# Padded V products in the short tiles, regrouped cell blocks and meta products, and a store on another queue, in an encoder block with neighbourhood attention

### What does this kernel compute?

```python
def mixer_layer(x, ...):                      # d = 1024, 16 heads of 64, 16 meta tokens before each sequence
    h = rms_norm(x, norm_g)
    u, g_pool, q, k, v, g_na = split(h @ w_in)          # six times 1024 columns
    pool_out = pool_mixer(u, w_pool, pool_scale) * silu(g_pool)      # centred means over 2/4/8/16 tokens
    na_out = neighborhood_attention(q, k, v, rpb, meta_bias) * silu(g_na)
    return x + concatenate([pool_out, na_out], axis=-1) @ w_out

# attention: the tokens form a grid 64 wide; each query sees 8 rows x 16 columns of keys, and the 16 meta keys
s_grid = q . k * 64**-0.5 + bias[rows, cols];  s_meta = q . k_meta * 64**-0.5 + meta_bias
p = softmax(concatenate([s_meta, s_grid]));    out = p_meta @ v_meta + p_grid @ v_grid
# then a final RMS norm; inputs x (8, 2048, 1024) and (4, 8192, 1024)
```

### What was edited?

V and meta products of the short tiles take 128 query columns in place of 64 (the buffers PM and PT are set to zero once, at the start of stage 2). The block order of the second head group is turned by one, so that the single-cell blocks of both head groups are issued in a row. Both meta products of the next tile are issued in the last step of a tile. The store of u is issued from ScalarE's queue, right behind its copy.

```diff
+                for i in range(2):
+                    S.op('vector', lambda e, i=i: e.memset(PM[i][:], 0.0), writes=[('PM', i, g) for g in range(2)])
+                    S.op('gpsimd', lambda e, i=i: e.memset(PT[i][:], 0.0), writes=[('PT', i, b) for b in range(4)])
...
@@ p2_zmm
-                            late.append(lambda: S.op('sync', lambda e: e.dma_start(out=u_d[r:r + 128, :], in_=Us[us][:]),
-                                                     reads=[('Us', us)], writes=[('u_d', c * 4 + j)], dma=('sU', us)))
+                            S.op('scalar', lambda e: e.dma_start(out=u_d[r:r + 128, :], in_=Us[us][:]),
+                                 reads=[('Us', us)], writes=[('u_d', c * 4 + j)], dma=('sU', us))
@@ unit_blocks
+                        if G == 1 and two:
+                            out = out[-1:] + out[:-1]
@@ p2_pvmeta
-                        banks[4 + par][0:n, 0:260], PM[t % 2][:, G, s, 0:n], VMb[:, G, par, :, :].rearrange('p a b -> p (a b)'),
+                        banks[4 + par][:, 0:260], PM[t % 2][:, G, s, :], VMb[:, G, par, :, :].rearrange('p a b -> p (a b)'),
@@ p2_pv
-                            banks[4 + par][0:n, jj * 65:(jj + 1) * 65], PT[ps][0:nk, bi, par * 4 + jj, 0:n],
+                            banks[4 + par][:, jj * 65:(jj + 1) * 65], PT[ps][0:nk, bi, par * 4 + jj, :],
@@ unit_step
-                    if s == 3 and G == 1 and b >= nb - 2 and t + 1 < NTL:
-                        p2_meta(t + 1, b - nb + 2)
+                    if s == 3 and G == 1 and b == nb - 1 and t + 1 < NTL:
+                        for g in range(2):
+                            p2_meta(t + 1, g)
```

### What does the profiler show before the change?

One profiled execution on the slowest core, in us unless ns is written; L12 is line 12 of the kernel. 1 busy time (PEld: TensorE's weight loads), 2 busy tenths in 40 slices (PEclk: granted clock), 3 DMA queues, 4 the chain that ended last, 5 costly groups with the idle time before them and its releaser, 6 DMA issues.

```text
span 1799.1 us, 39823 instructions; the slowest of 8 cores (1787.5 to 1799.1 us)
## 1 busy us (share of the span) xinstructions
PE 1711.1 (95%) x14216; PEld 891.3 (50%) x14216; DVE 998.5 (55%) x1893; ACT 823.5 (46%) x1231; POOL 107.7 (6%) x185
## 2 busy tenths in 40 slices
PE   4799999999999999998999999999999999999998
PEld 1344544444455554554555555444444444444443
DVE  2354534442465675665677775555665566546654
ACT  2346676331366764676666772332332233332332
POOL 1011021111000000000000010000000000000000
PEclk9899999999999999999999999999999999999999
DMA  9579788654545575576534457443144313441321
GB/s 264 199 222 282 230 238 247 196 160 153 161 124 154 147 201 143 143 182 163 128 115 125 149 159 252 170 170 121 58 162 170 146 56 139 170 158 65 118 94 59
DMA packets 111303, 287.64 MB, mean 160 GB/s; under 512 B 11203, under 2 KB 33219, under 8 KB 102535
## 3 DMA queue, kind: packets, MB, share of 16 engines
q1 hardware_dynamic: 66743, 169.45, 29.1%
q0 software_dynamic: 35152, 92.51, 18.4%
q10 hardware_dynamic: 9216, 23.14, 4.4%
HBM read 205.91 MB, written 100.90 MB: 171 GB/s over the span
## 4 chain that ended last, share of the span: by engine, by line
PE 85%; DMA 5%; ACT 3%; issue 3%; DVE 2%; SPq 1%; ACTq 0%; DVEq 0%; POOL 0%; POOLq 0%
PE bankpair L426 18%; PE bankpair L577 9%; PE bankpair L368 9%; PE bankpair L395 9%; PE bankpair L864 9%; PE bankpair L609 9%; PE bankpair L883 7%; PE bankpair L989 4%; PE bankpair L958 4%; DMA u_s<-sb_Us 2%; ACT sb_PT L964 2%; PE bankpair L556 1%; PE bankpair L977 1%; PE bankpair L356 1%; PE bankpair L401 1%
## 5 line engine op out<-in xcount | busy, mean ns | idle before, releaser
L964 ACT ACTIVATE sb_PT<-bankpair 128x1024 bf16<-128x1024 f32 (+1 forms) x368 | 318.6, 922 | 168.8 <-PE bankpair L958 83.1
L426 PE MATMUL bankpair<-sb_Wo,sb_MIX 128*128 128x512 bf16 x1536 | 333.5, 379 | 0.0
L970 DVE TENSOR_TENSOR sb_PT<-sb_PT,sb_FT 128x1024 bf16<-128x1024 bf16 (+1 forms) x264 | 175.2, 667 | 119.3 <-ACT sb_PT L964 117.7
L426 PEld LDWEIGHTS bankpair<-sb_Wo,sb_MIX 128*128 128x128 bf16 x1536 | 149.8, 98 | 178.4
L883 PE MATMUL bankpair<-sb_Wz,sb_HT 128*128 128x512 bf16 x768 | 201.8, 386 | 12.7 <-ACT sb_Us L215 10.7
L577 PE MATMUL bankpair<-sb_HT,sb_Wk 128*128 128x512 bf16 (+1 forms) x832 | 192.1, 386 | 8.0 <-DVE sb_Wk L213 4.3
L864 PE MATMUL bankpair<-sb_HT,sb_Wq 128*128 128x512 bf16 x768 | 191.7, 380 | 0.2
L609 PE MATMUL bankpair<-sb_Wv,sb_HT 128*128 128x512 bf16 x816 | 184.0, 379 | 0.0
L368 PE MATMUL bankpair<-sb_HT,sb_Wg 128*128 128x512 bf16 x768 | 182.6, 381 | 0.0
L395 PE MATMUL bankpair<-sb_HT,sb_Wg 128*128 128x512 bf16 x768 | 181.4, 379 | 0.0
L432 ACT ACTIVATE sb_junk<-sb_Y 128x1024 bf16<-128x1024 f32 x48 | 50.7, 1056 | 265.4 <-DVE sb_Y L429 265.4
(11 more groups left out here) (100 smaller groups left out, 1767.4 us busy)
## 6 DMA issues: line engine op xcount, KB each, us to landing
sb_X<-xall SPq DMA_DIRECT2D x51, 512.0 KB, 6.2
sb_XR<-xall SPq DMA_DIRECT2D x48, 512.0 KB, 6.0
y<-sb_O POOLq DMA_DIRECT2D x48, 512.0 KB, 5.2
sb_HT<-hT_s SPq DMA_DIRECT2D x23, 1024.0 KB, 8.5
sb_KR<-kT_s SPq DMA_DIRECT2D x14, 1024.0 KB, 8.0
sb_UW<-u_s SPq DMA_DIRECT2D x54, 256.0 KB, 10.0
kT_s<-sb_KTs POOLq DMA_DIRECT2D x13, 1024.0 KB, 8.5
v_s<-sb_Vs POOLq DMA_DIRECT2D x49, 260.0 KB, 3.5
```

The costliest lines, as they stand in the source:

```text
L426: S.op('tensor', lambda e, po=po, kc=kc, cg=cg, j=j: e.matmul(banks[po][:, :], MIX[:, kc, j * 128:(j + 1) * 128], Wo[kc // 4][:, kc % 4, c ...
L964: S.op('scalar', lambda e: e.activation(out=PT[ps][0:nk, bi, :, 0:n].rearrange('p (a b) q -> p a b q', a=2), in_=bank2[sp][0:nk, :].rearra ...
L970: S.op('vector', lambda e: e.tensor_tensor(out=PT[ps][0:nk, bi, :, 0:n], in0=PT[ps][0:nk, bi, :, 0:n], in1=bl['E'](hs), op=ALU.mult), read ...
```

### What were the times without the change?

| | |
|---|---|
| time, 3 runs | 1808.1 us median (1802.81 to 2061.82) |
| the profiled execution's own time | 1800.71 us |
| its span, slowest core | 1799.1 us (the cores: 1787.5 to 1799.1) |
| TensorE busy | 1711.1 us, 95% |
| VectorE busy | 998.5 us, 55% |
| ScalarE busy | 823.5 us, 46% |
| GpSimd busy | 107.7 us, 6% |
| granted clock of TensorE, mean of each core | 0.987 to 0.991 |
| chain that ended last | TensorE 85%, DMA 5%, ScalarE 3%, issue 3%, VectorE 2% |

### What was expected?

Stage 2 was taken as bound by TensorE, busy nearly throughout. The terms -13 (padding), -4 (order), -8 and +5 (store) sum to -20 us from 1808, predicted as 1787 us, range 1771 to 1807.

### What happened to the run time?

The kernel needs nearly the same time, 0.25% less.

The changed kernel took 1799.46 us (median of 20 runs), the kernel before 1804.37 us (median of 20); the ratio is 0.9975, with a 95% interval of 0.9964 to 0.9987. That is 4.5 us faster, where 20 were forecast. Some executions of either kernel, in which the cores of one die ran at a lower granted clock, are left out of every ratio.

The account below looks back on a forecast made before the run.

Parts of the forecast that it names:

- Padding, -13 us: V products in short tiles: about three array-form changes vanish per pair of steps, 0.3 us; 44 pairs save 13 us.
- The zeroing, taken as free: Start of stage 2: zeroing the buffers should fit beside the first 64 Q products, which last 14 us.
- Order of the blocks and meta products, -4 us: Single-cell blocks save one form change in 24 places, meta products one or two in 13 tiles; 0.1 us each.
- The store, -8 and +5 us: Store of u: 8 of TensorE's 10.7 us waiting for Us regained; 49 issues hold ScalarE 16 us, 5 reaching TensorE.

### Why was the prediction wrong in size?

The forecast was 20 us faster (1787 us; its own terms, from 1808, give 1788); 4.5 came (ratio 0.9975). The direction and the main mechanism held: in the short tiles TensorE's own work got shorter by as much as forecast. Two steps failed. The zeroing of the buffers was put at nothing, and the local savings were added up to the end as if no wait would grow with them. The gain was given back in new stalls of TensorE at the two ends of stage 2.

The largest single cause that one edit removed is the zeroing of PM. It was put ahead of the first copies of Q on VectorE, TensorE stood there for 1.67 us, and then a stretch of u products ran at 1.2 GHz. Moving only that zeroing to GpSimd took the ratio from 0.9975 to 0.9946, 5.2 us; by the traces it is 3.8 us of stage 2.

The larger part of what is missing lies in the last two tiles of stage 2, and it has several causes. They took 72.9 us in place of 69.1 before (mean of the eight cores), and with the savings forecast for them they should have taken about 64 (14 pairs of score steps at 0.3 us less, and 0.1 us for each change of form that the order saves). There TensorE stood for 4.3 us per core, as a mean of six, in gaps that end 2.2 to 2.8 us after the start of an instruction fetch (0.3 before). With the six gate and output weight loads held back to tile 13 the gap in tile 12 fell from some 3 us to 0.5 to 0.8, but gaps in tile 13 took its place. Some 6 us of the two tiles ran at 1.2 GHz (0.2 before), an estimated cost of up to 3 us. And with the six stores of these tiles put back on SyncE's queue they took 69.7 us in place of 72.8. These shares overlap, and no run separates them fully.

**Padding, -13 us.** The prediction took 0.3 us for each of 44 pairs of steps. The size was right: a pair of steps in a short tile went from 5.40 to 5.04 us. "Changing tiling mode (not just tile) drains the TensorE", says the Trainium skill, TensorEngine Tiling (Array Packing), Key Properties; this case's trace agrees, with 0.36 us less per pair where three such changes are gone. What failed is the step from 44 pairs to 13 us at the end. With the padding and the zeroing alone the kernel gained 0.0012, 2 us. In tiles 4 and 5 TensorE's idle time rose from 4.2 to 7.1 us and its granted clock fell from 0.99 to 0.96 while ScalarE waited for loads of the bias table (11.9 us on one core, 8.4 before) and late stores of u, and there the padding gave 1.0 us in place of 7. With all parts of the change those two tiles got 6.3 us shorter. In tile 13 the gain was 1.8 us with the padding alone, and with all parts the tile was 1.0 longer than before.

**The zeroing, taken as free.** The prediction said that it "should fit beside the first Q products". It compared the length of the zeroing with the 14 us of all Q products. What counts is when the first two banks have to be emptied: 16 products, 3.5 us, after the start. This step failed, and was worth 3.8 us by the traces, 5.2 by the ratios.

**Order of the blocks and meta products, -4 us.** Alone it measured 1.0014, that is 2.5 us slower. The wait of the meta products for QT went (5.2 to 0.7 us), but 2.1 us for VectorE and 1.4 us for the exponential into PM came in its place, and a stall of 2.5 to 3.8 us in tile 12 on every core looked at. The prediction counted only changes of form.

**The store, -8 and +5 us.** With the store alone moved to ScalarE's queue the kernel measured 0.9989 (0.9978 to 1.0000), 2 us faster, near the forecast net of 3. That is partly luck, since the benefit was over-sized and the cost had another size and place. The waits for the copy fell by 4.9 us and not by 8; the store takes nearly as long to land as before (median 4.8 us and 5.3, core 1), so the copy into the next buffer still waits. The issue takes 0.33 us on its row, but in the changed kernel's trace the operation behind it starts 0.57 us (median of 392) after the end of the copy, where without a store the next one can start up to 0.13 us before that end: by estimate some 0.65 us of ScalarE for each. Where this falls was also misjudged. In tiles 0 to 11 the store alone made stage 2 3.0 us shorter. In tiles 12 and 13, with little fill and ScalarE busy 84% of tile 12 already in the kernel before (30.6 of 36.3 us), it made it 4.2 us longer.

**What stays open.** The three parts alone gave ratios of 0.9988, 0.9989 and 1.0014, together 0.9991 as a product, against 0.9975 measured. In tiles 4 and 5 the parts alone gave 4.1 us together and the whole change 6.3, so they may help each other there, but the difference is within reach of the noise. Of the forecast of 20 us, the kernel with the zeroing moved has 10, and with the late stores also moved about 13 (0.9926). The rest lies in part in instruction stalls and stretches at 1.2 GHz in the last two tiles, which no run removed as a whole. Why the kernel before has hardly any of these stalls (one on six cores, against seven to ten in every other kernel) is not known either.

### What carries over to other kernels?

A saving of a few tenths of a microsecond that repeats reaches the end only as long as the loads, stores and copies around it have slack for the faster pace: look in each stage for what stands next in line before multiplying. Work that is added once "beside" something has to be placed by the first moment at which its engine is needed, not by the length of what runs beside it. And before moving a store to a compute engine's queue, look which stretches that engine sets the pace of, and leave the store elsewhere there.

### What did the runs show of the hardware?

TensorE can run out of instructions. Its stream comes in blocks of 16 KB on queue 8, 119 of them for 14216 products here, and the profile counts them with the data among the core's 16 DMA engines. Where many short products met full DMA engines (98.9% of the 16 in the stretch shown, for the two data queues), TensorE stood 2 to 5 us, and went on 2.2 to 2.8 us after the fetch had begun. The profile put such a gap down to "issue" or to whichever engine was last, here ScalarE. With five weight loads of 0.5 MB moved out of tile 12 the fetch began 24 to 83 products ahead and the stall there disappeared on all eight cores; other stalls came up in tile 13, where the loads now were.

The clock: after the 1.67 us of waiting at the start and the usual small waits before the u products, the stretch between 455 and 467 us was granted 0.86 on the mean, a part of it at 1.2 GHz. In the two kernels with that first wait 13 of 16 cores had such a stretch in tile 0, in the six without it 5 of 48. On core 1 the wait of 1.67 us was followed, 13 us after its end, by twenty products that took 1.4 us longer. In the last two tiles the granted clock was 0.96 in the changed kernel and 1.00 before. What in these tiles brought it down no run separates.
